# Transposes placed inside the product of the tile ahead, and a tile-by-tile order on VectorE and ScalarE at the layer border

## The chip, the cores and the metric

One core of one Trainium2 chip runs the whole program. The metric is the device time of one execution in microseconds (us); the median of three runs before is 2430.07 us (2427.24 to 2430.79). TensorE (PE) does the matrix products and the transposes by a product with an identity, VectorE (DVE) and ScalarE (ACT) the elementwise work, GpSimd (POOL) gathers rows by indirect DMA, and SyncE (SP) issues most other DMAs.

## The reference

One inference step of a two-layer backbone for 128 context tokens and 512 latent tokens with 1024 channels. Each layer normalises, scales and shifts its input per channel (adaLN), projects it with one wide matrix `w_in`, runs four token mixers, merges them, and then runs a routed mixture of experts:

```python
def trunk_layer(h, cond, lp, lam_init, ctx):
    mod = (jax.nn.silu(cond) @ lp['ada_w'] + lp['ada_b'])[:, None, :]
    sh1, sc1, g1, sh2, sc2, g2 = jnp.split(mod, 6, axis=-1)
    xm = rmsnorm(h, lp['norm1']) * (1.0 + sc1) + sh1
    proj = xm @ lp['w_in']
    ...
    h = h + g1 * (merged @ lp['w_out'])
    xm2 = rmsnorm(h, lp['norm2']) * (1.0 + sc2) + sh2
    h = h + g2 * hier_moe(xm2, lp['moe_wg'], ...)
```

What matters here is the end of `hier_moe` of layer 0 (each token's two expert rows are fetched, weighted, summed, multiplied by `g2` and added to `h`), and the `rmsnorm`, scale, shift and first columns of `xm @ w_in` that follow it, both at the program's start (layer 0) and at the border between the layers (layer 1).

## The kernel before

The 640 tokens are five tiles of 128 rows, t = 0 (context) to 4. Everything is float32. Per tile, four steps lead to the projections:

- `tile_std` (L435 to L437, ACT): sum of squares of the tile of `h` and its root.
- `scale_tile` (L452 to L457, DVE): the reciprocal of it and the row scaling into one of two buffers `xm2`. The semaphore `xm` counts it.
- `turn_tile` (L395 to L402, PE): eight 128x128 transposes into PSUM; `nt_ps` counts them.
- `copy_turned` (L439 to L445, ACT): eight copies from PSUM into `xt` with the adaLN scale and shift; only the last of them raises `nt_done`.

`project_all` (PE) then computes the projection as a list `items`. The first five items are the product of tile 0, 1, 2, 3 and 4 with the first chunk of `w_in` (413 columns); item i takes eight matmuls over the channel blocks, each of which the trace shows as two passes, and waits for `nt_done` of its tile. Items 5 and up use the next chunks over all tiles. Before item 5, `ada_half` (L268) multiplies a half of the next adaLN weights, after a wait on the semaphore `aw`. An item i of 4 or more also waits until item i - 4 has been copied out of its PSUM bank: even items by ACT (`copy_even`, L450), odd ones by DVE (`copy_odd`, L470), which both do after all their tile steps.

The order of the work is written out by hand: each engine runs its own list in program order, and semaphores tie the lists. Before, PE transposes tile i + 1 and then does the whole product of tile i.

At the layer border (`experts_scalar` and `experts_vector`) more comes ahead of each tile. POOL gathers both expert rows of each token. ACT weights the first (`weigh`, L2034), DVE adds the second, multiplies by the gate and adds to `h` (`fuse`, L2220 to L2222, three instructions), and the semaphore `fused` counts that. DVE fuses tile t and then scales tile t - 1. ACT weights tile t + 1, takes the sum of squares of tile t, and copies tile t - 1.

On SP, `load_later_chunks` runs at the border once `fused` has reached 5. It issues small bias loads, the store of `h` into `h_rows` (L367), and then the half of the adaLN weights (L262) that the first `ada_half` waits for.

Of the kernel before, what the change touches and what calls it, by code (L numbers as in the profile page):

```python
# [23 lines left out]
KD = D // P  # L24
# [3 lines left out]
NT = T // P  # L28
# [121 lines left out]
def build(nc, a, outs, where):  # L150
    ctx = ExitStack()
    ds = bass.ds
    with ctx:
# [241 lines left out]
        def turn_tile(pe, S, t):  # L395
            pe.wait_ge(S["xm"], t + 1)
            if t >= 2:
                pe.wait_ge(S["nt_done"], t - 1)
            for k in range(KD):
                ins = nc.tensor.transpose(bank(2 * (t % 2), 2)[:, k * P:(k + 1) * P],  # L400
                                          xm2[:, t % 2, k * P:(k + 1) * P], ident)
            ins.then_inc(S["nt_ps"], 1)  # L402

        def project_all(pe, S, turned):
            def project(i):
                n, kind, x0, x1, x2 = items[i]
                first = i == 0 or items[i - 1][0] != n
                if first:
                    pe.wait_ge(S[f"w{n % 3}"], 16 * (n // 3 + 1))
                if i >= 4:  # L410
                    pe.wait_ge(S["evac_a"] if i % 2 == 0 else S["evac_v"], (i - 4) // 2 + 1)
                for k in range(KD):
                    if kind == "feat":
                        lo, w = (0, CTX) if x2 == 0 else (CTX, LAT)
                        lhs, rhs = ring3[n % 3][:, k, x1 * P:(x1 + 1) * P], xt[:, k, lo:lo + w]
                    else:
                        w = x1
                        lhs, rhs = xt[:, k, x2 * P:(x2 + 1) * P], ring3[n % 3][:, k, 0:w]
                    ins = nc.tensor.matmul(psum[:, 4 + i % 4, 0:w], lhs, rhs, start=(k == 0), stop=(k == KD - 1))  # L419
                ins.then_inc(S["proj_ps"], 1)  # L420

            for t in range(turned, 1):
                turn_tile(pe, S, t)
            for i in range(len(items)):
                if turned <= i + 1 < NT:
                    turn_tile(pe, S, i + 1)
                if i < NT:
                    pe.wait_ge(S["nt_done"], i + 1)
                n = items[i][0]
                if n and items[i - 1][0] != n:  # L430
                    pe.wait_ge(S["aw"], 16 * n)
                    ada_half((n - 1) % 2, slotN, (n - 1) // 2).then_inc(S["mod_ps"], 1)
                project(i)

        def tile_std(own, S, t, junk):  # L435
            own.link(nc.scalar.activation(junk, h[:, t, :], ACT.Square, accum_out=ss[:, t:t + 1]))
# [174 lines left out]
        for l in range(DEPTH):  # L611
# [1070 lines left out]
            last = l == DEPTH - 1  # L1682
            X = XF if last else XN
# [218 lines left out]
            def experts_tensor(pe):  # L1902
# [58 lines left out]
                if not last:  # L1961
                    project_all(pe, X, 0)
# [32 lines left out]
            def experts_scalar(act):  # L1995
                def evac_x(j):
                    act.wait_ge(X["xt_ps"], j + 1)
                    if j >= 2:
                        act.wait_ge(X["h_ps"], j - 1)
                    nc.scalar.activation(xgT[:, j % 2, :], bank(0, 2), ACT.Copy).then_inc(X["xt_done"], 1)  # L2000

                act.wait_ge(M["row_done"], len(modulations))
                if l + 1 < DEPTH:
                    act.wait_ge(M["cols"], 2)
                evac_x(0)
                for j in range(MT + 1):
                    if j < MT:
                        act.wait_ge(X["h_ps"], j + 1)
                        if j >= 1:
                            act.wait_ge(X["hdn"], j)  # L2010
                        nc.scalar.activation(sgx, psum[:, 2 + j % 2, 0:256], ACT.Silu).then_inc(X["sig"], 1)  # L2011
                    if j == 0:
                        act.wait_ge(M["stored_mod"], 16 * stored_rows)
                    if j + 1 < MT:
                        evac_x(j + 1)
                    if j < MT:
                        act.wait_ge(X["ht_ps"], j + 1)
                        if j >= 1:
                            act.wait_ge(X["y_ps"], j)
                        nc.scalar.activation(hT, psum[:, 2 + j % 2, 0:256], ACT.Copy)\  # L2020
                            .then_inc(X["ht_done"], 1)
                    if j >= 1:
                        act.wait_ge(X["y_v"], j)
                        for hf in range(2):
                            at = unit_of(2 * (j - 1) + hf) * HS
                            act.dma_start(y_rows[at:at + HS, :], yv[hf * HS:(hf + 1) * HS, (j - 1) % 2, :])\
                               .then_inc(stX[(j - 1) % 2], 16)

                own = Own(act, X["own_a"])

                def weigh(t):
                    f1 = fin[2 * (t % 4)]
                    act.wait_ge(fX[t % 4], 32 * (t // 4 + 1))
                    own.send(nc.scalar.activation(f1, f1, ACT.Copy, scale=wtop[:, t, 0:1]), X["f1"])  # L2034

                def std_of(t):
                    act.wait_ge(X["fused"], t + 1)
                    if not last and t >= 2:
                        act.wait_ge(X["nt_ps"], t - 1)
                    tile_std(own, X, t, fjunk if last else xm2[:, t % 2, :])  # L2040

                own.link(nc.scalar.activation(ss[:, 0:1], eps_col, ACT.Sqrt))
                weigh(0)
                for t in range(NT):
                    if t + 1 < NT:
                        weigh(t + 1)
                    std_of(t)
                    if t >= 1 and not last:
                        copy_turned(act, own, X, t - 1)
                if not last:  # L2050
                    copy_turned(act, own, X, NT - 1)
                    copy_even(act, own, X)

            def merge_vector(v):
# [139 lines left out]
            def experts_vector(v):  # L2194
                vec = nc.vector
                def store_y(j):
                    v.wait_ge(X["y_ps"], j + 1)
                    if j >= 2:
                        v.wait_ge(stX[j % 2], 32 * (j // 2))
                    vec.tensor_copy(yv[:, j % 2, :], bank(4 + 2 * (j % 2), 2)).then_inc(X["y_v"], 1)  # L2200

                for j in range(MT + 1):
                    if j < MT:
                        v.wait_ge(X["sig"], j + 1)
                        if j >= 1:
                            v.wait_ge(X["ht_ps"], j)
                        vec.tensor_tensor(hid.rearrange("p (k q) -> p q k", k=2),  # L2207
                                          sgx.rearrange("p (q k) -> p q k", k=2),
                                          psum[:, 2 + j % 2, 256:512].rearrange("p (q k) -> p q k", k=2), ALU.mult)\
                            .then_inc(X["hdn"], 1)  # L2210
                    if j >= 1:
                        store_y(j - 1)
                v.wait_ge(X["g2"], 32)
                own = Own(v, X["own_v"])

                def fuse(t):
                    f1, f2 = fin[2 * (t % 4)], fin[2 * (t % 4) + 1]
                    v.wait_ge(fX[t % 4], 32 * (t // 4 + 1))
                    v.wait_ge(X["f1"], t + 1)
                    own.link(vec.scalar_tensor_tensor(f1, f2, wtop[:, t, 1:2], f1, ALU.mult, ALU.add))  # L2220
                    own.link(vec.tensor_tensor(f1, f1, g2b[:, 0 if t == 0 else 1, :], ALU.mult))  # L2221
                    own.tell(vec.tensor_tensor(h[:, t, :], h[:, t, :], f1, ALU.add), X["fused"])  # L2222

                def final_rows(t):
                    v.wait_ge(X["std"], t + 1)
                    own.link(vec.reciprocal(rstd[:, t:t + 1], rstd[:, t:t + 1]))
                    own.tell(vec.scalar_tensor_tensor(fout[:, t, :], h[:, t, :], rstd[:, t:t + 1], fgain,
                                                      ALU.mult, ALU.mult), X["done"])

                if last:  # L2230
                    v.wait_ge(X["gain"], 16)
                for t in range(NT + 1):
                    if t < NT:
                        fuse(t)
                    if t >= 1:
                        if last:
                            final_rows(t - 1)
                        else:
                            scale_tile(v, own, X, t - 1)
                if not last:  # L2240
                    copy_odd(v, own, X)

# [117 lines left out]
```

## Time and profile before

| | before |
|---|---|
| median of 3 runs | 2430.07 us |
| profiled execution | 2430.09 us, span 2428.0 us |
| PE busy | 2236.0 us (92%) |
| DVE busy | 864.6 us (36%) |
| ACT busy | 572.6 us (24%) |
| POOL busy | 566.8 us (23%) |
| mean granted clock of TensorE | 0.966 |

The busy shares are means over the whole span. The change touches two stretches: from 36 to 80 us after the span's start (layer 0) and from 1225 to 1270 us (the border).

### The profile page before, as it was taken

What the parts mean: (1) busy time and instruction counts of PE and PEld (TensorE: products, weight loads), DVE (VectorE), ACT (ScalarE), POOL (GpSimd) and SP (SyncE); (2) the same over time, 40 slices, a digit from 0 to 9 for tenths busy, and PEclk for the clock granted to TensorE, in tenths of its full rate; (3) what the DMA queues carried; (4) which work ended last, traced back from release to release, by engine and by line L of the source; (5) the groups of instructions that cost most, each with busy time, mean ns of one, the idle gap of its engine ahead of it and who ended that gap; (6) DMA issues with size and microseconds to landing.
All of it is one profiled execution on the core that took longest, in us unless ns stands there. A gap on an engine that the chain in (4) does not pass through costs nothing. (4 is left out here: it accounts for less than half of the span.)

```text
span 2428.0 us, 32473 instructions
## 1 busy us (share of the span) xinstructions
PE 2236.0 (92%) x12852; PEld 1362.1 (56%) x12852; DVE 864.6 (36%) x1715; ACT 572.6 (24%) x1166; POOL 566.8 (23%) x588
## 2 busy tenths in 40 slices
PE   4999999999999998899869999999999989969992
PEld 2555677776776654333245556777767766533330
DVE  0000555555444435011140008455644433331114
ACT  3100231113444411111140003112144443111112
POOL 0000202325000621555210002033420026045541
PEclk8999999999999998899979999999999999979996
DMA  9242212113110935989674312112211157169855
GB/s 357 106 168 70 60 57 68 53 41 102 36 51 33 361 130 218 363 313 349 215 254 156 119 22 85 57 54 67 80 58 34 34 203 278 46 256 376 314 180 181
DMA packets 188917, 364.57 MB, mean 150 GB/s; under 512 B 54416, under 2 KB 129872, under 8 KB 175072
## 3 DMA queue, kind: packets, MB, share of 16 engines
q1 hardware_dynamic: 135072, 201.44, 24.0%
q0 software_dynamic: 39168, 136.39, 14.8%
q10 hardware_dynamic: 14528, 24.69, 3.1%
q8 instruction: 102, 1.67, 0.3%
q14 instruction: 47, 0.39, 0.1%
HBM read 427.85 MB, written 54.10 MB: 198 GB/s over the span
## 5 line engine op out<-in xcount | busy, mean ns | idle before, releaser
L589 PE MATMUL psum<-arena,h 128*128 128x320 f32 x2048 | 615.8, 442 | 9.6 <-ACT h L607 6.6
L589 PEld LDWEIGHTS psum<-arena,h 128*128 128x128 f32 x2048 | 368.5, 191 | 146.0 <-ACT h L607 10.9
L419 PE MATMUL psum<-arena 128*128 128x413 f32 (+3 forms) x1184 | 387.4, 488 | 0.0
L419 PEld LDWEIGHTS psum<-arena 128*128 128x128 f32 x1184 | 209.3, 191 | 170.1 <-issue 170.1
L1923 PE MATMUL psum<-arena 128*64 128x512 f32 x1152 | 264.0, 612 | 11.3 <-DMA arena<-in_moe_w,wrow 8.9
L1662 POOL DMA_INDIRECT arena<-in_moe_w,wrow x144 | 143.1, 993 | 231.1 <-DVE wrow L2155 187.8
L1923 PEld LDWEIGHTS psum<-arena 128*64 128x64 f32 x1152 | 83.1, 140 | 167.2 <-issue 164.0
L1816 PE MATMUL psum<-arena 128*128 128x320 f32 x512 | 138.8, 433 | 6.3 <-DVE arena L2062 3.3
L1827 PE MATMUL psum<-arena 128*128 128x512 f32 x320 | 140.5, 594 | 0.0
L470 DVE COPY arena<-psum 128x413 f32<-128x413 f32 (+2 forms) x36 | 17.6, 489 | 333.4 <-PE psum L419 332.3
L1946 PE MATMUL psum<-arena 128*64 128x512 f32 x576 | 131.4, 598 | 0.9 <-ACT arena L2020 0.9
L1816 PEld LDWEIGHTS psum<-arena 128*128 128x128 f32 x512 | 97.0, 190 | 47.6 <-DVE arena L2062 4.3
L1495 DVE TENSOR_REDUCE small<-psum 128x1 f32<-128x640 f32 (+1 forms) x120 | 82.2, 712 | 113.8 <-PE psum L1325 113.7
L2207 DVE TENSOR_TENSOR small<-small,psum 128x256 f32<-128x256 f32 x36 | 21.9, 610 | 274.6 <-ACT small L2011 274.6
L1157 POOL TENSOR_TENSOR arena<-arena 128x1280 f32<-128x1280 f32 x2 | 5.8, 2892 | 476.0 <-ACT arena L925 476.0
L2249 POOL COPY arena<-arena 128x320 f32<-128x320 f32 x32 | 14.3, 453 | 423.5 <-DVE arena L2062 423.5
L1418 ACT ACTIVATE arena<-psum,small 128x640 f32<-128x640 f32 (+1 forms) x120 | 84.1, 704 | 78.1 <-DVE small L1495 78.1
L450 ACT ACTIVATE arena<-psum 128x413 f32<-128x413 f32 (+2 forms) x38 | 20.4, 545 | 347.6 <-PE psum L419 347.6
L2062 DVE TENSOR_TENSOR arena<-arena,psum 128x320 f32<-128x320 f32 x128 | 62.1, 488 | 102.5 <-ACT arena L1976 100.2
L1827 PEld LDWEIGHTS psum<-arena 128*128 128x128 f32 x320 | 59.7, 190 | 69.2 <-issue 68.9
L1356 PE MATMUL psum<-arena 128*128 128x64 f32 x672 | 89.9, 278 | 5.0 <-ACT arena L1431 5.0
L1356 PEld LDWEIGHTS psum<-arena 128*128 128x128 f32 x672 | 81.6, 191 | 17.1 <-ACT arena L1431 9.5
(320 smaller groups left out, 2738.6 us busy)
## 6 DMA issues: line engine op xcount, KB each, us to landing
arena<-in_ada_w SPq DMA_DIRECT2D x24, 2048.0 KB, 11.6
h<-in_w_in SPq DMA_DIRECT2D x32, 1024.0 KB, 5.4
gate_rows<-h SPq DMA_DIRECT2D x128, 160.0 KB, 1.8
arena<-gate_rows SPq DMA_DIRECT2D x16, 1280.0 KB, 10.4
y_rows<-arena ACTq DMA_DIRECT2D x72, 256.0 KB, 6.5
arena<-in_w_in SPq DMA_DIRECT2D x8, 1652.0 KB, 8.2
arena<-in_w_branch SPq DMA_DIRECT2D x16, 512.0 KB, 9.9
arena<-mod_rows SPq DMA_DIRECT2D x16, 512.0 KB, 7.3
```

The lines of the kernel that those rows point to most:

```text
L419: ins = nc.tensor.matmul(psum[:, 4 + i % 4, 0:w], lhs, rhs, start=(k == 0), stop=(k == KD - 1))
L589: ins = nc.tensor.matmul(psum[:, gate_bank(i), 0:HT], gw[c % 2][:, k, f:f + P], gate_xt[:, k, half:half + HT], start=(k == 0), stop=(k == ...
L1356: ins = nc.tensor.matmul(o_ps, PT[i % 2][:, k, :], val, start=(k == 0), stop=(k == nkt - 1))
L1418: own.send(nc.scalar.activation(E2[i % 2][:, u, 0:nk], bank(2 * (n % 2), 2)[:, 0:nk], ACT.Exp, bias=mx[:, n % 2:n % 2 + 1], accum_out=lsm[ ...
L1495: own.send(vec.tensor_reduce(mx[:, n % 2:n % 2 + 1], bank(2 * (n % 2), 2)[:, 0:nk], AX.X, ALU.max, negate=True), B["mx"])
L1662: nc.gpsimd.indirect_dma_start(out=wup[u % NS][:, i * 2048:(i + 1) * 2048], out_offset=None, in_=rows, in_offset=bass.IndirectOffsetOnAxis ...
L1816: ins = nc.tensor.matmul(psum[:, 4 + i % 4, 0:HT], wbr[slot][:, k, f * P:(f + 1) * P], oT[:, 2 * n + k, half * HT:(half + 1) * HT], start= ...
L1827: ins = nc.tensor.matmul(psum[:, i % 2, :], mT[:, k, t * P:(t + 1) * P], wout[:, k, c * 512:(c + 1) * 512], start=(k == 0), stop=(k == KD ...
L1923: ins = nc.tensor.matmul(psum[hf * HS:(hf + 1) * HS, 2 + j % 2, :], xgT[:, j % 2, c0:c0 + HS], w13[:, :, k, :], start=(k == 0), stop=(k == ...
L1946: ins = nc.tensor.matmul(psum[hf * HS:(hf + 1) * HS, 4 + 2 * (j % 2) + c, :], hT[:, c0:c0 + HS], w2[:, k, c * 512:(c + 1) * 512], start=(k ...
L2062: own.send(vec.tensor_tensor(pr[:, i % 2, 0:HT], sg[:, i % 2, :], psum[:, 4 + i % 4, 0:HT], ALU.mult), M["prod"])
L2207: vec.tensor_tensor(hid.rearrange("p (k q) -> p q k", k=2), sgx.rearrange("p (q k) -> p q k", k=2), psum[:, 2 + j % 2, 256:512].rearrange( ...
```

## The change

In `project_all` the product of an item is cut at channel block 5 of 8. PE now does blocks 0 to 4 of tile i, then the transposes of tile i + 1, then blocks 5 to 7 of tile i. At the border ACT weights tiles 0 and 1 first; then, in layer 0's border only, it takes for each tile t the sum of squares, weights tile t + 1 (from t = 1), and copies tile t's transposes. DVE fuses and scales the same tile before it goes on to the next. After the last layer the order on ACT and DVE is as it was.

```diff
-            def project(i):
+            def project(i, k0, k1):
...
-                for k in range(KD):
+                for k in range(k0, k1):
...
-                ins.then_inc(S["proj_ps"], 1)
+                if k1 == KD:
+                    ins.then_inc(S["proj_ps"], 1)
...
             for i in range(len(items)):
-                if turned <= i + 1 < NT:
-                    turn_tile(pe, S, i + 1)
                 if i < NT:
                     pe.wait_ge(S["nt_done"], i + 1)
...
-                project(i)
+                project(i, 0, 5)
+                if i + 1 < NT:
+                    turn_tile(pe, S, i + 1)
+                project(i, 5, KD)
...
                 weigh(0)
+                weigh(1)
                 for t in range(NT):
-                    if t + 1 < NT:
-                        weigh(t + 1)
                     std_of(t)
-                    if t >= 1 and not last:
-                        copy_turned(act, own, X, t - 1)
+                    if last:
+                        if t + 2 < NT:
+                            weigh(t + 2)
+                    else:
+                        if t >= 1 and t + 1 < NT:
+                            weigh(t + 1)
+                        copy_turned(act, own, X, t)
                 if not last:
-                    copy_turned(act, own, X, NT - 1)
                     copy_even(act, own, X)
...
                 for t in range(NT + 1):
                     if t < NT:
                         fuse(t)
-                    if t >= 1:
-                        if last:
+                    if last:
+                        if t >= 1:
                             final_rows(t - 1)
-                        else:
-                            scale_tile(v, own, X, t - 1)
+                    elif t < NT:
+                        scale_tile(v, own, X, t)
```

PE's list at the layer border before, from the first transposes on. Here b8 is `xm`, b10 is `nt_done`, b2 is the arrival of the first chunk of `w_in`; a matmul row here is two passes in the trace.

```order
L400 MATMUL psum<-consts,arena 128x128 [waits b8]
L400 MATMUL psum<-consts,arena 128x128 x7
L400 MATMUL psum<-consts,arena 128x128 [waits b8]
L400 MATMUL psum<-consts,arena 128x128 x7
L419 MATMUL psum<-arena 128x413 [waits b2,b10]
L419 MATMUL psum<-arena 128x413 x7
L400 MATMUL psum<-consts,arena 128x128 [waits b10,b8]
L400 MATMUL psum<-consts,arena 128x128 x7
L419 MATMUL psum<-arena 128x413 [waits b10]
```

The same place after.

```order
L400 MATMUL psum<-consts,arena 128x128 [waits b8]
L400 MATMUL psum<-consts,arena 128x128 x7
L419 MATMUL psum<-arena 128x413 [waits b2,b10]
L419 MATMUL psum<-arena 128x413 x4
L400 MATMUL psum<-consts,arena 128x128 [waits b8]
L400 MATMUL psum<-consts,arena 128x128 x7
L419 MATMUL psum<-arena 128x413 x3
L419 MATMUL psum<-arena 128x413 [waits b10]
L419 MATMUL psum<-arena 128x413 x4
L400 MATMUL psum<-consts,arena 128x128 [waits b10,b8]
```

Between the transposes of a tile and the first matmul that waits for their copy, eight matmuls of the tile ahead stood before, and three stand now.

ACT's list at the border before, from the second weighting on: L2034 is `weigh`, L436 and L437 are `tile_std`, L443 is `copy_turned`; b32 is `fused`, b9 is `nt_ps`, f1 and f2 are arrivals of gathered rows.

```order
L2034 ACTIVATE arena<-arena,small 128x1024 [waits f1]
L436 ACTIVATE arena,small<-h 128x1024 [waits b32]
L437 ACTIVATE small<-small 128x1 [waits b5]
L2034 ACTIVATE arena<-arena,small 128x1024 [waits f2,b7]
L436 ACTIVATE arena,small<-h 128x1024 [waits b32]
L437 ACTIVATE small<-small 128x1 [waits b5]
L443 ACTIVATE arena<-psum,small 128x128 [waits b9,b7]
L443 ACTIVATE arena<-psum,small 128x128 x7
```

The same place after, where the lines have moved by two.

```order
L2036 ACTIVATE arena<-arena,small 128x1024 [waits f1]
L438 ACTIVATE arena,small<-h 128x1024 [waits b32]
L439 ACTIVATE small<-small 128x1 [waits b5]
L445 ACTIVATE arena<-psum,small 128x128 [waits b9,b7]
L445 ACTIVATE arena<-psum,small 128x128 x7
L438 ACTIVATE arena,small<-h 128x1024 [waits b32]
L439 ACTIVATE small<-small 128x1 [waits b5]
L2036 ACTIVATE arena<-arena,small 128x1024 [waits f2,b7]
```

The copy of tile 0 now stands ahead of the sum of squares of tile 1 and of the weighting of tile 2.

DVE's list at the border before: L2220 to L2222 are `fuse`, L454 and L457 `scale_tile`; b7 is the semaphore of `tile_std`.

```order
L2222 TENSOR_TENSOR h<-h,arena 128x1024 [waits b6]
L2220 SCALAR_TENSOR_TENSOR arena<-arena,small 128x1024 [waits b19,f1,b32]
L2221 TENSOR_TENSOR arena<-arena 128x1024 [waits b6]
L2222 TENSOR_TENSOR h<-h,arena 128x1024 [waits b6]
L454 RECIPROCAL small<-small 128x1 [waits b7,b32]
L457 TENSOR_SCALAR arena<-h,small 128x1024 [waits b6]
```

And after:

```order
L2227 TENSOR_TENSOR h<-h,arena 128x1024 [waits b6]
L456 RECIPROCAL small<-small 128x1 [waits b7,b32]
L459 TENSOR_SCALAR arena<-h,small 128x1024 [waits b6]
L2225 SCALAR_TENSOR_TENSOR arena<-arena,small 128x1024 [waits b19,f1,b8]
L2226 TENSOR_TENSOR arena<-arena 128x1024 [waits b6]
L2227 TENSOR_TENSOR h<-h,arena 128x1024 [waits b6]
```

The fusing of the next tile now stands behind the scaling of this one, and that waits for ACT.

## Rows read from the trace of the kernel before

**Rows 1.** The page's first line

```profile
span 2428.0 us, 32473 instructions
```

**Rows 2.** Windows: busy us and instructions per engine, granted clock, DMA share, GB/s

```profile
46.50:80.00 33.50, 33.48 (x116) 19.93 (x120) 4.14 (x11) 15.55 (x44) 0.00 (x0) 0.94 0.56 199
1230.00:1262.00 32.00, 28.68 (x103) 18.05 (x104) 16.08 (x22) 22.26 (x56) 0.00 (x0) 0.87 0.73 267
```

**Rows 3.** Waits, 1200 to 1262: total us, times, longest us

```profile
PE psum L400 <- DVE arena L457: 28.2, 2, 25.3
```

**Rows 4.** Timeline of PE, 45 to 82: start us, duration us, instructions

```profile
46.52 1.97 PE L400 MATMUL psum<-consts,arena 128*128 128x128 f32 x8 [10.87 <-DVE arena L457]
...
54.95 1.04 PE L400 MATMUL psum<-consts,arena 128*128 128x128 f32 x8
55.83 5.71 PE L419 MATMUL psum<-arena 128*128 128x413 f32 x16
...
68.67 11.26 PE L419 MATMUL psum<-arena 128*128 128x413 f32 x32
79.86 1.93 PE L268 MATMUL psum<-arena,cond 128*32 128x256 f32 x32
```

**Rows 5.** Timeline of ACT, layer 0

```profile
36.05 2.90 ACT L443 ACTIVATE arena<-psum,small 128x128 f32<-128x128 f32 x8 [26.77 <-DVE small L300]
...
48.59 2.90 ACT L443 ACTIVATE arena<-psum,small 128x128 f32<-128x128 f32 x8 [1.60 <-PE psum L400]
51.34 1.09 ACT L436 ACTIVATE arena<-h 128x1024 f32<-128x1024 f32 x1
52.56 0.29 ACT L437 ACTIVATE small<-small 128x1 f32<-128x1 f32 x1
56.09 2.90 ACT L443 ACTIVATE arena<-psum,small 128x128 f32<-128x128 f32 x8 [3.24 <-PE psum L400]
...
71.63 0.95 ACT L450 ACTIVATE arena<-psum 128x413 f32<-128x413 f32 x2
```

**Rows 6.** DMA issues from 10 to 15 us: the last column is us to landing

```profile
arena<-in_w_in SPq DMA_DIRECT2D x1, 1652.0 KB, 26.8
```

**Rows 7.** Timeline of ACT and DVE at the border

```profile
1226.80 0.29 ACT L437 ACTIVATE small<-small 128x1 f32<-128x1 f32 x1
...
1229.65 0.75 DVE L457 TENSOR_SCALAR arena<-h,small 128x1024 f32<-128x1024 f32 x1
...
1235.28 1.18 ACT L2034 ACTIVATE arena<-arena,small 128x1024 f32<-128x1024 f32 x1
...
1236.59 1.28 DVE L2220 SCALAR_TENSOR_TENSOR arena<-arena,small 128x1024 f32<-128x1024 f32 x1 [1.36 <-ACT arena L2034]
...
1239.17 1.23 DVE L2222 TENSOR_TENSOR h<-h,arena 128x1024 f32<-128x1024 f32 x1
...
1245.76 0.16 DVE L454 RECIPROCAL small<-small 128x1 f32<-128x1 f32 x1
```

**Rows 8.** Timeline of PE at the border

```profile
1235.29 1.97 PE L400 MATMUL psum<-consts,arena 128*128 128x128 f32 x8 [2.86 <-DVE arena L457]
...
1256.98 11.26 PE L419 MATMUL psum<-arena 128*128 128x413 f32 x32
1268.17 1.93 PE L268 MATMUL psum<-arena,cond 128*32 128x256 f32 x32
```

**Rows 9.** Timeline of SP's queue at the border

```profile
1249.89 0.43 SPq L262 DMA_DIRECT2D arena<-in_ada_w  x1
```

**Rows 10.** DMA issues from 1249.8 to 1252 us

```profile
arena<-in_ada_w SPq DMA_DIRECT2D x1, 2048.0 KB, 13.6
```

**Rows 11.** Windows of 0.5 us; granted clock third from the right

```profile
36.50:37.00 0.50, 0.00 (x0) 0.00 (x0) 0.00 (x0) 0.50 (x3) 0.00 (x0) 0.89 0.75 312
50.50:51.00 0.50, 0.50 (x3) 0.33 (x2) 0.00 (x0) 0.50 (x3) 0.00 (x0) 0.96 1.18 238
1238.00:1238.50 0.50, 0.50 (x2) 0.17 (x2) 0.50 (x1) 0.50 (x2) 0.00 (x0) 0.62 1.06 338
```

More of the change, by code:

```diff
@@ L404, in project_all @@
         def project_all(pe, S, turned):
-            def project(i):
+            def project(i, k0, k1):
                 n, kind, x0, x1, x2 = items[i]
                 first = i == 0 or items[i - 1][0] != n
-                if first:
+                if first and k0 == 0:
                     pe.wait_ge(S[f"w{n % 3}"], 16 * (n // 3 + 1))
-                if i >= 4:
+                if i >= 4 and k0 == 0:
                     pe.wait_ge(S["evac_a"] if i % 2 == 0 else S["evac_v"], (i - 4) // 2 + 1)
-                for k in range(KD):
+                for k in range(k0, k1):
                     if kind == "feat":
```

## The prediction

> **What bounds the kernel now.** I read the page first: it gives the span [rows 1] and says that PE is busy for nearly all of it. So only places where PE waits can pay, and places where it will wait can cost. The windows come next. PE is busy for 33.48 of 33.50 us from 46.5 to 80 us, and for 28.68 of 32 us from 1230 to 1262 [rows 2]. The waits name the gap at the border: PE stands 28.2 us in two waits for the row scaling on DVE, and the longer one, 25.3 us, is mostly the gathers and the first fuse [rows 3]. Then the timelines, engine by engine, for who is late. In both stretches PE never waits for ACT's copies: the copy of a tile starts 1.14 us after its transposes (56.09 after 54.95) and lasts 2.90 [rows 4, 5], and the eight matmuls that stand behind the transposes take longer than that. That cover is what the change cuts.
>
> **Units.** From the transposes of a tile to the first matmul behind them PE takes 0.88 us (54.95 to 55.83). A full tile is 6.42 us (55.83 to 68.67 is two of them) [rows 4]. So the sixteen passes take 5.54 us, one pass 0.346, ten passes (blocks 0 to 4) 3.46, six passes (blocks 5 to 7) 2.08. At the lower clock level a pass costs twice as much, 0.69, and the copy starts 2.07 us after the transposes (48.59 after 46.52) [rows 4, 5].
>
> **The new cycle per tile.** Call x the start of a tile's transposes. The copy ends at x + 1.14 + 2.90 = x + 4.04, and with a hand-over of 0.06 its product can start at x + 4.10. PE has work until x + 0.88 + 2.08 = x + 2.96. It then waits 1.14 us. The next transposes start 3.46 later, so a tile takes 7.56 us against 6.42. There are four such hand-overs in each layer. Nothing hides this wait, since every later item stands behind it in PE's list. Against it stands what the change buys: the first ten passes run before the first awaited transposes.
>
> The Trainium skill, "ScalarE: Activation LUTs", section "What ACT_TABLE_LOAD costs", would price one such copy by a fixed part, a per-element part and 93 ns for each pointer operand: 373 + 107 less 93 of overlap, 386 ns, so 3.09 us for eight as an estimate. The row says 2.90. By the page each wait would be 0.19 us longer, eight of them 1.5 us in all. I leave that out.
>
> **Layer 0.** The first chunk of weights was issued at 10.25 and lands 26.8 later, at 37.05 [rows 6]; the copy of tile 0 ends at 38.95 [rows 5]. So blocks 0 to 4 of tile 0 run from 39.0. Even wholly at the lower clock (6.9 us) they are done by 45.9, before the transposes of tile 1 at 46.52, whose start the arrival of the latent rows sets and which doesn't move. If they raise the clock, those transposes run at full speed and x1 = 46.52. Then the products of tiles 1, 2 and 3 start at 50.62, 58.18 and 65.74, and the transposes of tile 4 at 69.20. Its copy ends at 73.24. The product of tile 4 also needs item 0 out of its bank, and ACT does that behind the copy: two such copies take 0.95 us and start 0.15 before the end of the last tile copy [rows 5], so the bank is free at about 73.24 - 0.15 + 0.5 = 73.6. Before, that copy ended long ahead of PE's need. The product starts at 73.65 and ends 5.6 later, at 79.25. Before, the next work on PE (L268) started at 79.86 [rows 4]. Gain 0.6 us. The bound on the other side: if the gap ahead of 46.52 leaves the clock low, the copy starts 0.93 later and the six passes take 4.2, so the product of tile 1 starts at 46.52 + 1.76 + 4.2 = 52.5 instead of 50.6, a loss of 1.3 net. The nearer row is the one with the clock up, as PE has worked for 5 us by then. I take -0.3, between -0.6 and +1.3.
>
> **The border, the start.** DVE now scales tile 0 right after fusing it. It waits for ACT's root, which ends at 1227.09 [rows 7], and the scaling (0.16 + 0.75 and two hand-overs) ends at 1228.1 where it was 1230.4. Transposes at 1228.1 at the low clock, copy at 1230.2 to 1233.1, and the product of tile 0 starts at 1233.15 (its weights were loaded some 20 us earlier). The price is on ACT: the root of tile 1 stands behind that copy, so it is ready at 1232.95 + 1.5 = 1234.5 (L443 lets go after 2.75, and a root takes 1.51 from L436 to its end [rows 5]), and tile 1 is scaled at 1235.45, where it was 1235.23. That is still ahead of the ten passes. These start at the low clock. In this trace it rose 4.0 us after PE took up steady work at 46.52 and 2.9 after 1235.29 [rows 4, 8, 11]. With 4.0, 5.8 passes run slow and 4.2 fast: 5.45 us, x1 = 1238.6. Bounds: all fast, 1236.6; all slow, 1240.1.
>
> **The border, the products.** Then the same cycle: products of tiles 1, 2, 3 at x1 + 4.10, + 11.66 and + 19.22, transposes of tile 4 at x1 + 22.68, its product (with the same wait for item 0's bank, 0.4) at x1 + 27.2, done at x1 + 32.8 = 1271.4. Before, L268 started at 1268.17 [rows 8]. That is +3.2 us.
>
> **The border, the queue behind it.** The copy of a tile now stands ahead of the next tile's root, weighting and fuse, and `fused` releases SP's list. The last fuse follows this chain from x2 = x1 + 7.56: copy of tile 2 at + 1.14, root of tile 3 at + 2.75, its end + 1.5, weighting + 1.18, hand-over 0.13, fuse 3.81 (1236.59 to 1239.17 + 1.23) [rows 7]: x2 + 10.5 = x1 + 18.1 = 1256.7. Before, it ended just ahead of 1245.76 [rows 7]. So everything that SP issues there comes 11.0 us later, the eight small loads, the store of `h` and the adaLN half. That half was issued at 1249.89 and took 13.6 us [rows 9, 10], so it was there at 1263.5, 4.7 us before PE asked. Now it lands at 1274.5. PE is ready at 1271.4 and waits a further 3.1 us. So L268 starts at 1274.5, and the border costs +6.3. As all terms hang on x1, its bounds give +4.3 and +7.8. The later loads follow semaphores that PE raises, and move with it.
>
> **The clock in that last wait.** A gap of 3.1 us can lower the clock again. In this trace it fell at about 36.6, less than 1 us into a gap that another had shortly preceded [rows 11]. If it falls, the 32 passes of L268 and some of the next matmuls run at half speed for up to 4.0 us, which costs up to 2.0. If it doesn't, nothing. I take +1.0. For the waits of 1.14 us within the products I count no fall, since no row here shows one in so short a gap by itself; the third rival prices it.
>
> The Trainium skill, "TensorE: Matmul & The Clock Gate", section "HAM oscillation — how this bites in real kernels", says that short gaps do no harm and only longer waits send the clock back. Taken at its word, this last term would be 0 and the time 1.0 us lower. The row at 36.5 does not agree with it fully, so the half stays.
>
> **Sum.** -0.3 + 6.3 + 1.0 = +7.0 us on the profiled execution's 2430.09, which lies 2.1 over its span and at the median of the runs, 2430.07. The forecast is 2437.1. Its own range goes from 2434.1 (x1 all fast, no clock loss) to 2440.2.
>
> **The rivals.**
> First, the early start wins and the copies don't hold PE: with no waits at all, layer 0 would end at 46.52 + four transposes of 0.88 + 2.08 + 4 x 5.54 = 74.3, 5.6 us early, and the border at about 1266, 2 us early: 2422.4, faster. For it speaks that DVE scales tile 0 2.3 us sooner. Against it: 2.90 us of copy over 2.08 us of passes, and both are rows. 4%.
> Second, only the products count: the adaLN half comes in time, since its queue drains faster or the last fuse is earlier. Then +3.2 - 0.3 = 2433.0, no measurable change. Against it, 13.6 us from issue to landing with a margin of 4.7. 15%.
> Third, the clock falls again and again in the broken stretches, and 33 us at each place run partly low. If a third of both stretches' 67 us of PE work does, that is some 11 us of low clock, 5.5 lost: 2442.6, slower. 8%.
> Fourth, the change does little: PE's early work merely moves idle time and the rest cancels, 2430. Against it the lists, which leave three matmuls of cover. 3%.
> The forecast has 70%.
>
> **How the numbers follow.** A difference under 0.2% (4.9 us, 2425.2 to 2434.9) can't be told from none in this kernel. Slower: the forecast but for its lowest twentieth, and the third rival, 0.75. Same: the second, the fourth and that twentieth, 0.21. Faster: the first, 0.04. For 8 in 10 the range has to take in most of the second case and the bounds of the forecast: 2432.5 to 2440.5. It leaves out the first, the third, the fourth and a little of the others.
>
> **What would show it.** In layer 0: L419 work on PE from 39.0; four PE waits for ACT's copy of about 1.1 us each, and L268 within 1.5 us of 79.9. At the border: transposes at 1228.1, the next at about 1238.6, four waits of 1.1, the last fuse ending near 1256.7, and a wait of L268 for `in_ada_w` of about 3 us that ends near 1274.5. The forecast is wrong if PE shows no waits for the copies, or if L268 starts without waiting for its weights.

## The result and the profile after

The changed kernel takes 2438.77 us (median of 20 runs, 2433.36 to 2443.39). The kernel before, run beside it, takes 2431.33 us (20 runs, 2426.24 to 2435.30). The ratio is 1.0030, with a 95% interval from 1.0023 to 1.0037: 7.4 us slower. The forecast was +7.0 us, 2437.1 us, with a range of 2432.5 to 2440.5.

The page's first lines, to be held against [rows 1]:

```profile
span 2436.3 us, 32473 instructions
...
PE 2239.7 (92%) x12852; PEld 1361.2 (56%) x12852; DVE 864.5 (35%) x1715; ACT 573.3 (24%) x1166; POOL 566.8 (23%) x588
```

The number of instructions is the same as before. The span has grown by 8.3 us and PE's busy time by 3.7. The waits from 1200 to 1275 us name what is new (columns as in [rows 3]):

```profile
PE psum L400 <- DVE arena L459: 23.5, 1, 23.5
PE psum L419 <- ACT arena L445: 5.8, 4, 3.1
PE psum L268 <- DMA arena<-in_ada_w: 3.4, 1, 3.4
PE psum L419 <- ACT arena L452: 1.5, 1, 1.5
```

Before, PE had one kind of wait here [rows 3]. Now it waits once for DVE, four times for ACT's copies (L445 is the L443 of before), once for item 0's bank (L452) and once for the adaLN half. Of the four, the longest (3.1 us) is for the copy of tile 0, ahead of the first product, and the other three take 0.9 us each. The fourth cut product, that of tile 4, waits for its copy too, but item 0's bank comes free a little later, so the wait is put down to L452.

The timeline of PE in layer 0, to be held against [rows 4]:

```profile
40.16 5.26 PE L419 MATMUL psum<-arena 128*128 128x413 f32 x10 [3.35 <-ACT arena L445]
46.91 1.10 PE L400 MATMUL psum<-consts,arena 128*128 128x128 f32 x8 [1.50 <-DVE arena L459]
47.84 2.25 PE L419 MATMUL psum<-arena 128*128 128x413 f32 x6
51.06 3.73 PE L419 MATMUL psum<-arena 128*128 128x413 f32 x10 [0.97 <-ACT arena L445]
54.64 1.04 PE L400 MATMUL psum<-consts,arena 128*128 128x128 f32 x8
55.51 2.25 PE L419 MATMUL psum<-arena 128*128 128x413 f32 x6
58.73 3.73 PE L419 MATMUL psum<-arena 128*128 128x413 f32 x10 [0.97 <-ACT arena L445]
62.30 1.04 PE L400 MATMUL psum<-consts,arena 128*128 128x128 f32 x8
...
74.49 5.79 PE L419 MATMUL psum<-arena 128*128 128x413 f32 x16 [1.41 <-ACT arena L452]
80.20 1.93 PE L268 MATMUL psum<-arena,cond 128*32 128x256 f32 x32
```

Ten passes run early, in time that was idle. Behind each tile's transposes six passes are left, and then PE waits for the copy. The wait is 1.1 us from start to start of the instructions, of which the row gives 0.97, since the matmul ahead counts as busy a little longer. A tile takes 7.66 us (54.64 to 62.30), where it took 6.42. From the transposes of tile 1 to L268 it is 33.29 us, as against 33.34 before [rows 4]: the early passes and the waits cancel.

The border on PE, to be held against [rows 8]:

```profile
1225.96 1.97 PE L400 MATMUL psum<-consts,arena 128*128 128x128 f32 x8 [23.48 <-DVE arena L459]
1230.98 5.47 PE L419 MATMUL psum<-arena 128*128 128x413 f32 x10 [3.05 <-ACT arena L445]
1236.29 1.04 PE L400 MATMUL psum<-consts,arena 128*128 128x128 f32 x8
...
1263.69 5.79 PE L419 MATMUL psum<-arena 128*128 128x413 f32 x16 [1.47 <-ACT arena L452]
1272.84 3.21 PE L268 MATMUL psum<-arena,cond 128*32 128x256 f32 x32 [3.37 <-DMA arena<-in_ada_w]
1275.98 6.34 PE L419 MATMUL psum<-arena 128*128 128x128 f32 x26
```

And SP's queue there, to be held against [rows 9]. The first row is issued 0.02 us after the end of the first fuse, the second after the end of the last:

```profile
1223.36 1.02 SPq L361 DMA_DIRECT2D arena<-in_w_in  x2
1254.38 0.34 SPq L254 DMA_DIRECT2D arena<-in_ada_b  x1
...
1258.51 0.43 SPq L262 DMA_DIRECT2D arena<-in_ada_w  x1
```

This execution reached the border 2.3 us sooner than the one before, by a difference in the stretch that the change doesn't touch. So I count from the end of the first fuse (1225.59 before, 1223.33 after). L268 came 42.58 us later before and comes 49.51 us later now: +6.9 us. It then takes 3.21 us instead of 1.93, at the lower clock: +1.3 more. The border costs 8.2 us in these two executions.

### The profile page after: what moved, and what is told of

The parts are those of the page before. It is cut to its first block and busy times, and to the rows that moved or that the text cites. A ratio compares the mean times of both kernels' runs of the same rounds, so it can differ in the third digit from the quotient of the medians.

```text
span 2436.3 us, 32473 instructions
## 1 busy us (share of the span) xinstructions
PE 2239.7 (92%) x12852; PEld 1361.2 (56%) x12852; DVE 864.5 (35%) x1715; ACT 573.3 (24%) x1166; POOL 566.8 (23%) x588
## 5 line engine op out<-in xcount | busy, mean ns | idle before, releaser
L2254 POOL COPY arena<-arena 128x320 f32<-128x320 f32 x32 | 14.3, 453 | 424.8 <-DVE arena L2067 424.8
L452 ACT ACTIVATE arena<-psum 128x413 f32<-128x413 f32 (+2 forms) x38 | 20.4, 546 | 348.7 <-PE psum L419 348.7
```

## The experiments

Each kernel was run beside the kernel before on the same chip; times are medians in us, 20 runs of the changed kernel, 7 of the last in the table and 11 of each other. PE's cut alone is `pe_only`, ACT's and DVE's order alone `border_only`; the cuts at 3 and 4 with the half first are `split_3_ada` and `split_4_ada`, and the early passes without waits `early_first`. "Border" below is the time from the end of the first fuse to the start of L268, "layer 0" the start of L268 there, both from one profiled execution.

| kernel | time, before beside it | ratio, 95% | layer 0 | border |
|---|---|---|---|---|
| before | | | 79.86 | 42.58 |
| the change | 2438.77, 2431.33 | 1.0030 (1.0023 to 1.0037) | 80.20 | 49.51 |
| PE's cut alone | 2432.67, 2428.93 | 1.0015 (1.0006 to 1.0024) | 81.79 | 48.81 |
| ACT's and DVE's order alone | 2434.18, 2428.93 | 1.0020 (1.0011 to 1.0029) | 80.44 | 45.98 |
| change, adaLN half first | 2430.60, 2428.93 | 1.0006 (0.9997 to 1.0015) | 79.66 | 46.45 |
| change, cut at 3 | 2431.78, 2428.93 | 1.0008 (0.9999 to 1.0017) | 78.98 | 47.00 |
| before, adaLN half first | 2429.00, 2428.32 | 1.0002 (0.9993 to 1.0011) | 79.68 | 43.79 |
| change, cut at 4, half first | 2426.69, 2428.32 | 0.9994 (0.9985 to 1.0003) | 79.04 | 44.16 |
| change, cut at 3, half first | 2425.07, 2428.32 | 0.9989 (0.9980 to 0.9998) | 78.55 | 41.83 |
| early passes in layer 0, no waits | 2424.45, 2428.32 | 0.9982 (0.9973 to 0.9991) | 74.93 | 42.42 |
| change in layer 0 alone | 2427.71, 2430.37 | 0.9996 (0.9987 to 1.0005) | 80.04 | 43.92 |
| best of each place | 2422.54, 2430.37 | 0.9971 (0.9960 to 0.9982) | 74.66 | 42.13 |

The ratio with its interval is worked out from all runs and isn't the quotient of the two medians, from which it differs by up to 0.0007. Differences below are judged by the interval.

### PE's cut alone

PE's part of the change stays in both layers; at the border ACT and DVE have their lists of before. Against the changed kernel:

```diff
-                weigh(1)
                 for t in range(NT):
+                    if t + 1 < NT:
+                        weigh(t + 1)
                     std_of(t)
...
+                    if t >= 1 and not last:
+                        copy_turned(act, own, X, t - 1)
...
+                            scale_tile(v, own, X, t - 1)
-                    elif t < NT:
-                        scale_tile(v, own, X, t)
```

> The product is cut at block 5 in both layers, ACT and DVE keep the order of before at the border. Theory (the copy of a tile lasts 3.2 us and only 2.1 us of passes cover it, and the late adaLN half comes from the border's ACT order alone): four PE waits of about 1.1 us in each layer, no wait of L268 for its weights, L268 at the border 47.8 us after the first fuse has ended (42.6 before, 49.5 in the changed kernel); time +5 us against before, 1.0021. Rival (the adaLN half is late because PE's cut slows the copies): L268 waits about 3 us here too, +8 us.

It took 1.0015 of the time before, where 1.0021 was expected, and 48.8 us at the border instead of 47.8. The waits for the copies are there, and L268 doesn't wait for its weights:

```profile
1246.14 3.73 PE L419 MATMUL psum<-arena 128*128 128x413 f32 x10 [0.97 <-ACT arena L445]
...
1269.57 5.79 PE L419 MATMUL psum<-arena 128*128 128x413 f32 x16 [1.41 <-ACT arena L452]
1275.28 1.93 PE L268 MATMUL psum<-arena,cond 128*32 128x256 f32 x32
```

Its last fuse ended 24.6 us after the first (SP's first small load at 1251.09, its first L361 at 1226.50), so the half was issued early enough. PE's cut does hold up the last fuse (24.6 us behind the first, where it was 20.1 before), but PE asks for the half later still. The rival falls: PE's cut alone doesn't make the half late. In layer 0 it met something else. Its ten early passes had begun sooner, the gap ahead of tile 1 was 2.89 us instead of 1.50, and the transposes behind it ran at the lower clock:

```profile
37.87 6.05 PE L419 MATMUL psum<-arena 128*128 128x413 f32 x10 [3.35 <-ACT arena L445]
46.81 1.97 PE L400 MATMUL psum<-consts,arena 128*128 128x128 f32 x8 [2.89 <-DVE arena L459]
48.57 7.82 PE L419 MATMUL psum<-arena 128*128 128x413 f32 x16
```

That put L268 at 81.79, 1.6 us later than in the changed kernel, the side of layer 0 that the prediction had bounded at +1.3. The run profiled here is the slowest of the eleven (2435.93 us against a median of 2432.67), so its stretches need not be those of a usual run.

### ACT's and DVE's order alone

ACT's and DVE's part of the change stays; `project_all` is that of before. Against the changed kernel, the main lines:

```diff
+                if turned <= i + 1 < NT:
+                    turn_tile(pe, S, i + 1)
...
-                project(i, 0, 5)
-                if i + 1 < NT:
-                    turn_tile(pe, S, i + 1)
-                project(i, 5, KD)
+                project(i)
```

> PE keeps the order of before, ACT and DVE take the new order at the border. Theory: PE never waits for a copy, but the last fuse ends about 28.4 us after the first instead of 20.1, so the adaLN half lands 8 us later and L268 waits some 3 us for it and then runs at the low clock: +4.5 us, 1.0019. Rival (the new order on ACT and DVE is harmless by itself, only the cut costs): no change, 1.000.

It took 1.0020, as the theory had it. PE waits for no copy, and yet for the half:

```profile
1234.88 6.25 PE L419 MATMUL psum<-arena 128*128 128x413 f32 x16
...
1254.97 11.26 PE L419 MATMUL psum<-arena 128*128 128x413 f32 x32
1269.05 2.69 PE L268 MATMUL psum<-arena,cond 128*32 128x256 f32 x32 [2.82 <-DMA arena<-in_ada_w]
```

The last fuse ended 28.4 us after the first (1251.45 against 1223.09 in SP's list). The half was issued at 1255.58 and landed 13.4 us later. This run is one of the faster ones (2431.01 us against a median of 2434.18). So each part of the change loses by itself at the border, and by another wait.

### The adaLN half first

```diff
+            load_ada_half(sp, layer, 2, 0, slotN, S["aw"])
             load_ada_rows(sp, layer, 2, 3, biasN, "norm2", gainN, S["rows_in"])
             sp.dma_start(h_rows, h[:, :, :]).then_inc(S["h_out"], 16)
-            load_ada_half(sp, layer, 2, 0, slotN, S["aw"])
```

> The changed kernel with the adaLN half issued ahead of the eight small loads and of the store of h. Theory: the wait of L268 for its weights (3.4 us) goes and with it the low clock behind it (1.3 us): 4.7 us faster than the changed kernel, +2.7 us against before, 1.0011; the copies' waits stay. Rival (the gap at L268 only hides another wait of the same end, for item 0's bank or for the small loads): stays at 1.003.

It took 1.0006, 2.4 thousandths under the changed kernel's ratio, or 5.8 us where 4.7 were expected. Nothing but the order of SP's list differs, and the half lands 8.4 us after its issue at 1252.65 instead of 14.3:

```profile
1261.95 5.79 PE L419 MATMUL psum<-arena 128*128 128x413 f32 x16 [1.47 <-ACT arena L452]
1267.66 1.93 PE L268 MATMUL psum<-arena,cond 128*32 128x256 f32 x32
```

L268 follows the products at once and runs at the higher clock level. The copies' waits stay, and with them the border is 46.45 us, 3.9 more than before, where the prediction had +3.2 without the half's wait. The same move was then made in the kernel before, as the control:

> The kernel before with only the adaLN half moved ahead of the small loads and the store of h. Theory (the half was in time before, so its place paid nothing there): no change, 1.000; L268 follows the products at once as before. Rival (an earlier half is worth something in itself, or the later small loads and store cost something): off 1.000 by more than 0.001, and then the gain of the same move in the changed kernel isn't the wait's.

1.0002: no difference that can be told. The move pays only where the half is late.

### The place of the cut

```diff
-                project(i, 0, 5)
+                project(i, 0, 3)
                 if i + 1 < NT:
                     turn_tile(pe, S, i + 1)
-                project(i, 5, KD)
+                project(i, 3, KD)
```

> The changed kernel with the cut at block 3 instead of 5, so that 3.5 us of passes stand behind the transposes. Theory: the waits for the copies go in both layers (a copy is ready 4.1 us after the transposes begin, PE has 4.3 us of work); layer 0 reaches L268 at about 76 instead of 80 us; at the border the products end 5 us earlier but L268 waits 6 us for its adaLN half; +2 us against before, 1.001. Rival (the transposes inside a product cost by themselves, by the switch between two accumulations): PE's tile stays at 7.6 us, 1.003.

The transposes still stand inside the product, but with ten passes behind them no copy is waited for; two rows of the border:

```profile
1247.16 5.71 PE L419 MATMUL psum<-arena 128*128 128x413 f32 x16
...
1267.78 3.44 PE L268 MATMUL psum<-arena,cond 128*32 128x256 f32 x32 [4.49 <-DMA arena<-in_ada_w]
```

The first row is a tile's last ten passes and the next tile's first six, with nothing between that shows. A tile in layer 0 takes 6.42 us again, as before. A switch between two accumulations costs nothing that shows there, so the rival falls. At the border a tile takes 6.5 to 6.7 us, and the transposes there start right behind the row scaling on DVE:

```profile
1245.42 0.75 DVE L459 TENSOR_SCALAR arena<-h,small 128x1024 f32<-128x1024 f32 x1
1246.23 1.09 PE L400 MATMUL psum<-consts,arena 128*128 128x128 f32 x8
```

With the copies out of the way, the new chain of copy, root and scaling sets the pace there. The time was 1.0008 where the theory had 1.001, but its parts came out otherwise. In layer 0 the gain was 0.9 us instead of 4, since the clock fell in the gap ahead of tile 1 (4.45 us), and at the border L268 waited 4.5 us instead of 6. Then both waits were taken away together:

> The changed kernel with the cut at block 3 and the adaLN half first: both waits taken away. Theory: PE works without a gap from the transposes of tile 1 on in both layers; from the end of the first fuse to L268 42.4 us at the border (42.6 before); in layer 0 L268 at about 79 where the clock falls in the 4.5 us gap ahead of tile 1, 76 where it doesn't; -1 to -3 us, 0.999 to 1.000. Rival (a third cost is left, the transposes inside the product or the late small loads): 1.001 or more.

0.9989: faster than before by a little (the interval ends at 0.9998), with 41.83 us at the border. In layer 0 L268 came at 78.55; the clock had not risen yet in the six early passes, and the transposes of tile 1 ran at the lower level. And with a cut between the two:

> As the one before, but cut at block 4, so that 2.8 us of passes and 0.9 of transposes stand against 4.1 us until the copy is ready. Theory (the wait is the difference): four waits of 0.45 us in each layer and a tile of 6.9 us between 6.4 and 7.6, a time 4 us above the cut at 3. Rival (any wait for a copy costs about 1 us, whatever its cover): a tile of 7.5.

```profile
1249.40 3.04 PE L419 MATMUL psum<-arena 128*128 128x413 f32 x8 [0.21 <-ACT arena L445]
1252.27 1.04 PE L400 MATMUL psum<-consts,arena 128*128 128x128 f32 x8
```

Cut at 3, 4 and 5, the wait for a copy shows in the trace as 0, 0.2 to 0.3 and 0.9 to 1.0 us, and a tile takes 6.4 to 6.7, 6.9 to 7.0 and 7.6 to 7.7 us: it shrinks with the passes behind the transposes. The tile is what was forecast. The whole time (2426.69) was only 1.6 us above that of the cut at 3, less than the 4 expected, but the two intervals overlap widely.

### Layer 0 by itself

The change in layer 0 alone, with the border as before:

> The change in layer 0 alone: product cut at block 5 around the next tile's transposes; at the border the order of before on all engines. Theory (five early blocks and four waits of 1.1 to 1.5 us cancel): L268 within 1 us of 79.9, 1.000, so all of the changed kernel's loss is the border's. Rival (the four waits in layer 0 cost as much as those at the border): +4 us, 1.0017.

0.9996 and L268 at 80.04: no change that can be told, as in the traces. The early passes could pay if only their loss were avoided. The next kernel has the border of before; in `project_all`, where `turned` is 1 in layer 0 (tile 0 has been transposed by then) and 0 at the border, it differs from the changed kernel by:

```diff
             for i in range(len(items)):
+                if (turned == 0 or i >= 1) and i + 1 < NT:
+                    turn_tile(pe, S, i + 1)
                 if i < NT:
                     pe.wait_ge(S["nt_done"], i + 1)
...
                 project(i, 0, 5)
-                if i + 1 < NT:
-                    turn_tile(pe, S, i + 1)
+                if turned == 1 and i == 0:
+                    turn_tile(pe, S, 1)
                 project(i, 5, KD)
```

> The kernel before at the border on all engines. In layer 0 alone blocks 0 to 4 of tile 0 run ahead of the transposes of tile 1, blocks 5 to 7 behind them, then the transposes of tile 2, and from there the order of before (transposes of the tile after next, then a whole product). Theory (the early ten passes are worth about 5 us if no copy is waited for more than once): one wait of 1 us for the copy of tile 1, whose cover is 0.9 + 2.1 + 0.9 us, then none; L268 at 75 us instead of 80; 2424, 0.998. Rival (what is gained early is lost again, as in the changed kernel, whatever the order): 1.000.

```profile
46.64 1.09 PE L400 MATMUL psum<-consts,arena 128*128 128x128 f32 x8 [1.33 <-DVE arena L461]
47.57 2.25 PE L419 MATMUL psum<-arena 128*128 128x413 f32 x6
49.65 1.04 PE L400 MATMUL psum<-consts,arena 128*128 128x128 f32 x8
50.79 5.81 PE L419 MATMUL psum<-arena 128*128 128x413 f32 x16
...
74.93 1.93 PE L268 MATMUL psum<-arena,cond 128*32 128x256 f32 x32
```

0.9982, and L268 at 74.93 instead of 79.86. The copy of tile 1 is waited for once, for about 0.3 us behind two sets of transposes and six passes; from there on every copy has a whole product over it. The expected 2424 us and 75 us were met; the wait was shorter than the 1 us expected.

### The best of each place

Layer 0 as in the last kernel; at the border the changed order on ACT and DVE, the cut at 3 and the half first. Against the changed kernel, without the move of the half:

```diff
+                if turned == 1 and 1 <= i and i + 1 < NT:
+                    turn_tile(pe, S, i + 1)
...
-                project(i, 0, 5)
-                if i + 1 < NT:
+                cut = 5 if turned == 1 else 3
+                project(i, 0, cut)
+                if i == 0 or (turned == 0 and i + 1 < NT):
                     turn_tile(pe, S, i + 1)
-                project(i, 5, KD)
+                project(i, cut, KD)
```

> Layer 0 with the order of early_first; the border with the changed order on ACT and DVE, the cut at block 3 and the adaLN half first. Theory (what was measured at each place adds up: layer 0 5 us earlier at L268, the border 0.7 us shorter from the end of the first fuse to L268, 41.8 against 42.6): -5 us, 0.998, the least time of all. Rival (the border's new order gives nothing once its waits are gone, the gain of the cut at 3 was layer 0's): 0.9985 and 42.6 us at the border.

```profile
74.66 1.93 PE L268 MATMUL psum<-arena,cond 128*32 128x256 f32 x32
...
1257.49 1.93 PE L268 MATMUL psum<-arena,cond 128*32 128x256 f32 x32
```

It has the lowest ratio of all: 2422.54 us, 0.9971, with an interval (0.9960 to 0.9982) that excludes the kernel before and the changed one. It overlaps that of early_first (0.9973 to 0.9991), so these two can't be told apart for certain. Layer 0 gives 5.2 us. The border gives 0.5 us in this execution and 0.8 in the one with the cut at 3 and the half first, while kernels whose border had the order of before read 42.4 to 43.9 there; these differ in how long the first product runs at the lower clock (6.22 us in the one, 7.72 in the other). So the border's own part is too small to tell from these, and the rival, that the border's new order gives nothing, stays open. The measured 7.8 us (7.0 by the ratio) are more than the 5.2 seen in layer 0; the interval, 4.4 to 9.7, contains the 5 expected, and what the rest is stays open.

## Why the prediction was right, point by point

- **The copy's cover.** Forecast: the product at x + 4.10, a wait of 1.14 us, a tile of 7.56. Measured: x + 4.09 (54.64 to 58.73) and 7.66. What was missed is that ten passes behind a wait take 3.57 us, not 3.46 (58.73 to 62.30): starting again costs 0.11. The cuts at 3 and at 4 show that the wait is what the cover leaves of the copy's time.
- **Layer 0.** Forecast -0.3, with -0.6 if the clock stays up. It stayed up (the transposes took 1.10 us), and from the transposes of tile 1 to L268 it was -0.05. Against the -0.6, three restarts at 0.11, products that started 0.05 (tile 1) and 0.08 us (tile 4) later behind their transposes than forecast, and a last product of 5.71 instead of 5.6 are the difference. Alone the change in layer 0 measured 0.9996. The term was 0.25 off, within its bounds. But the bound of +1.3 was too narrow: in PE's cut alone, where the early passes ended sooner and the gap grew to 2.9 us, L268 came 1.6 us later counted from the transposes of tile 1. The slow start itself was priced rightly (9.4 us from the transposes of tile 1 to those of tile 2, forecast and measured); the bound was short because it stood on the gain of 0.6 that wasn't there.
- **The border's start.** Forecast: first transposes 2.3 us sooner relative to the first fuse, ten passes in 5.45 us. Measured: 2.63 us behind the fuse's end where before had 4.87, so 2.2 sooner, and 5.31 us (1230.98 to 1236.29). The working read the clock's rise in the trace before a little too early: 0.62 over the half microsecond from 1238.0 [rows 11] puts it at 1238.4, 3.1 us after 1235.29 and not 2.9. The 4.0 that it went by was read rightly.
- **The queue behind it.** Forecast: the last fuse 31.1 us behind the first, measured 31.0 (1254.38 against 1223.36). Forecast: L268 +6.3, measured +6.9; the adaLN half took 14.3 us from issue to landing instead of the 13.6 taken over from before. ACT's order alone gave the late half without the cut, and with the half moved to the front of SP's list the wait was gone. The second rival, in which the half comes in time, is out.
- **The clock.** Forecast +1.0 as the half of a range of 0 to 2. It fell at 1272.1 us, 2.6 us into the wait of 3.37 us, and L268 took 1.3 us longer. So the term was 1.3. The Trainium skill's rule in "TensorE: Matmul & The Clock Gate", section "HAM oscillation — how this bites in real kernels", that only longer waits send the clock back, taken at its word (no loss), is not borne out. The clearest row is that of ACT's and DVE's order alone: behind a wait of only 2.82 us L268 took 2.69 us instead of 1.93. The measurement decides. Taking the half of a range was a guess that lay near. The row that it rested on was misread: 0.89 from 36.50 to 37.00 [rows 11] means that the clock fell at 36.9, 1.2 us into the gap, and not at 36.6 and under 1 us into it.
- **The sum.** Forecast +7.0; in the two traces -0.05 + 8.2 = +8.2, in the runs +7.4 (+5.6 to +9.0). In the traces all three terms came out dearer than forecast (by 0.25, 0.6 and 0.3 us), so it is partly luck that the runs' median lies only 0.4 us from the forecast. It is luck, too, that 8.2 so nearly makes up the 8.3 us between the spans: against the kernel before L268 in layer 0 came 0.3 us later, the untouched stretch behind it was 2.6 us shorter and the stretch behind L268 at the border 2.4 us longer. The forecast's own upper bound, 2440.2, is not what its bounds add up to: -0.3 + 7.8 + 2.0 gives 2439.6. By their ratios the two parts alone cost 3.6 and 4.9 us, 8.5 together, which the intervals can't tell from the 7.4 of both.
- **The rivals.** The first (the early start wins) was wrong for this change and true of another order: early_first takes the same ten passes ahead and keeps them, and the prediction had priced that at 5.6 us in layer 0, where 4.9 were found. The fourth, that nothing changes, is excluded by the interval of the ratio. The third, a clock that falls in every short wait, is out. The window of layer 0 in the changed kernel (columns as in [rows 2]) shows PE waiting and the granted clock at 1.00 throughout:

```profile
46.50:80.00 33.50, 28.76 (x102) 16.20 (x102) 4.50 (x12) 15.93 (x43) 0.00 (x0) 1.00 0.56 200
```

## What to carry to other kernels

Work that stands between a hand-over and the instruction that waits for its result is cover; count it in time against the latency of the hand-over before it is moved in front (here 4.1 us from transposes to usable copy, against 3.0 left and 6.4 before). An order that serves one tile sooner can delay the last one (here its fuse, by 11 us), and what a counter of all tiles releases (here a 2 MB load behind eight small ones and a store) may be what the critical engine asks for next. Where idle time ahead of a late input can take work, take it once, and then go back to the order in which every copy has a whole product over it; here that gave 3.9 us by the medians and 4.4 by the ratio, with an interval from 2.2 to 6.6.

## What the runs showed of the hardware

The granted clock of TensorE has two levels here, 1.00 (2.4 GHz) and 0.50 (1.2 GHz). Its answer to a gap isn't fixed by the gap's length alone. In front of the transposes of tile 1 in layer 0, after the early passes, gaps of 1.30 to 2.29 us kept the higher level (transposes of 1.09 to 1.10 us) in five executions. In PE's cut alone the level fell 2.1 us into the gap of 2.89 us, and with the cut at 3 it fell 3.3 us into the gap of 4.45 us; the transposes then took 1.97 us. With the cut at 3 and the half first they took 1.97 us as well, but there the level had been low all through the early passes, so its gap of 3.03 us shows nothing. In the kernel before it fell 1.2 us into a gap, behind only 0.66 us of work that followed another wait.

The fall can also come after the gap. With ACT's and DVE's order alone L268 started at 1269.05 behind a wait of 2.82 us, and the level fell 1.0 us later, with PE at work (columns as in [rows 2]):

```profile
1268.00:1269.00 1.00, 0.00 (x0) 0.00 (x0) 0.00 (x0) 0.00 (x0) 0.00 (x0) 1.00 1.01 370
1269.00:1270.00 1.00, 0.95 (x20) 0.61 (x24) 0.00 (x0) 0.00 (x0) 0.00 (x0) 1.00 1.06 349
1270.00:1271.00 1.00, 1.00 (x16) 0.50 (x12) 0.00 (x0) 0.00 (x0) 0.00 (x0) 0.54 1.06 352
```

With the cut at 4 it fell 0.3 us after the transposes of tile 1 had started, behind a gap of 2.30 us, and they took 1.70 us. At the border L268 took 2.69, 3.21 and 3.44 us behind waits of 2.82, 3.37 and 4.49 us, and 1.93 where it didn't wait. So work pulled forward into idle time can end too early for its own good: in PE's cut alone it ended at 43.9 us instead of 45.4, and L268 came 1.6 us later than in the changed kernel.

The 2 MB adaLN half took 13.3 to 14.3 us from issue to landing where it was issued behind the small loads and the store of `h` (seven executions), and 7.7 to 8.4 us where it was issued ahead of them (five).

In the stretch that no kernel changed, from L268 in layer 0 to the end of the first fuse, the twelve profiled executions differ by 5.6 us (1140.7 to 1146.3). From the end of L268 at the border to the end of the program they differ by 4.8 us (1155.5 to 1160.3). That is as much as the effects measured here, so single spans can't be compared; the stretches can, with the care that where the clock rises or falls moves them too (the border by 1.5 us between executions with the same order there), and the medians with their intervals.
